# Gated recurrence in a hybrid encoder layer: per-head gate work ordered by halves of the tokens

**Profile.** How to read it: one execution, slowest core, us unless ns; L and a number is a source line. 1 busy time by engine, 2 the same in 40 slices (tenths; PEclk the granted TensorE clock), 3 DMA queues, 4 the chain that set the end, 5 groups by cost and what they waited for, 6 DMA issues and landing times.

```text
span 1362.3 us, 18948 instructions; the slowest of 8 cores (1354.0 to 1362.3 us)
## 1 busy us (share of the span) xinstructions
PE 1252.6 (92%) x7473; PEld 610.5 (45%) x7616; DVE 757.6 (56%) x1227; ACT 566.2 (42%) x1008; POOL 262.3 (19%) x245
## 2 busy tenths in 40 slices
PE   5999999897878688899999997888999999999997
PEld 2445555444444344444444443433444444444443
DVE  5750111357878752544455447776547557463588
ACT  3556777647585624722222225562230210213222
POOL 0016340041514230044444431000000000000000
PEclk9999999998979889999999999998999999999999
DMA  9701040011020430864434328207143312230022
GB/s 193 222 1 55 29 64 2 0 17 24 9 32 8 83 81 5 160 119 76 79 66 76 72 85 199 56 2 107 17 62 45 50 32 31 34 60 0 32 97 119
DMA packets 43373, 85.16 MB, mean 63 GB/s; under 512 B 2706, under 2 KB 25618, under 8 KB 42260
## 3 DMA queue, kind: packets, MB, share of 16 engines
q0 software_dynamic: 30480, 39.85, 20.8%
q1 hardware_dynamic: 12804, 44.09, 9.8%
HBM read 110.67 MB, written 13.11 MB: 91 GB/s over the span
## 4 chain that ended last, share of the span: by engine, by line
PE 74%; DVE 12%; ACT 8%; issue 3%; DMA 2%; POOL 1%; SPq 0%; DVEq 0%; POOLq 0%; ACTq 0%
PE pp L1060 15%; PE pp L1049 15%; PE pp L1010 12%; PE pp L1015 6%; PE pp L831 5%; ACT big L1070 4%; PE pp L754 3%; PE pp L723 3%; PE pp L766 2%; DVE big L1351 2%; PE pp L751 2%; PE pp L828 2%; DVE big L1447 2%; PE pp L727 2%; ACT big L1164 2%
## 5 line engine op out<-in xcount | busy, mean ns | idle before, releaser
L1070 ACT ACTIVATE big<-pp 128x512 f32<-128x512 f32 (+5 forms) x614 | 388.7, 652 | 679.8 <-PE pp L1049 266.5
L1351 DVE TENSOR_TENSOR big<-pp,big 128x512 f32<-128x512 f32 (+2 forms) x496 | 322.2, 656 | 329.5 <-ACT big L1070 155.7
L1049 PE MATMUL pp<-big 128*128 128x512 bf16 x1002 | 224.0, 381 | 1.3 <-issue 0.2
L1060 PE MATMUL pp<-big 128*128 128x512 bf16 x1003 | 221.5, 379 | 1.1
L1010 PE MATMUL pp<-big 128*128 128x512 bf16 x752 | 179.9, 379 | 2.2 <-ACT big L1070 1.4
L1060 PEld LDWEIGHTS pp<-big 128*128 128x128 bf16 x1024 | 100.3, 98 | 121.3 <-issue 0.8
L1049 PEld LDWEIGHTS pp<-big 128*128 128x128 bf16 x1024 | 100.2, 98 | 118.9 <-issue 1.7
L831 PE MATMUL pp<-big 128*128 128x512 bf16 x491 | 123.6, 400 | 10.3 <-ACT big L1070 8.4
L1010 PEld LDWEIGHTS pp<-big 128*128 128x128 bf16 x768 | 75.1, 98 | 91.7 <-issue 1.3
L1015 PE MATMUL pp<-big 128*128 128x512 bf16 x376 | 97.5, 379 | 0.4
L170 POOL DMA_DIRECT2D big<-w_ff x16 | 13.1, 821 | 378.8 <-PE pp L1049 165.0
(11 more groups left out here) (114 smaller groups left out, 1229.5 us busy)
## 6 DMA issues: line engine op xcount, KB each, us to landing
big<-x SPq DMA_DIRECT2D x32, 512.0 KB, 10.4
big<-w_ff POOLq DMA_DIRECT2D x16, 1024.0 KB, 11.0
y<-big SPq DMA_DIRECT2D x25, 512.0 KB, 2.6
big<-w_mg POOLq DMA_DIRECT2D x8, 768.0 KB, 11.0
big<-y SPq DMA_DIRECT2D x9, 512.0 KB, 17.0
big<-w_hgs POOLq DMA_DIRECT2D x16, 256.0 KB, 5.2
big<-nab SPq DMA_DIRECT2D x8, 448.0 KB, 3.6
big<-w_na POOLq DMA_DIRECT2D x3, 1024.0 KB, 13.2
```

Of the source, the lines that this page charges most:

```text
L1049: pe.go(e.matmul(out=bk, lhsT=w1[g % 2][:, kc, fb * 128:(fb + 1) * 128], rhs=x1T[:, kc, tb * 512:(tb + 1) * 512], start=(kc == 0), stop=(k ...
L1060: pe.go(e.matmul(out=bk, lhsT=hT[g_ % 3][:, fb, i * 128:(i + 1) * 128], rhs=w2[g_ % 3][:, fb, hf * 512:(hf + 1) * 512], start=(g_ == g and ...
L1070: act.go(e.activation(out=out, in_=in_, func=func, scale=scale), s)
L1351: dve.go(e.tensor_tensor(out=out, in0=in0, in1=in1, op=op), s)
```

**Starting point.**

| | before |
|---|---|
| median of 2 runs | 1361.6 us (1360.46 to 1362.73) |
| the profiled execution, its time | 1363.3 us |
| its span on the slowest core | 1362.3 us (cores 1354.0 to 1362.3) |
| PE busy | 1252.6 us, 92% |
| DVE busy | 757.6 us, 56% |
| ACT busy | 566.2 us, 42% |
| POOL busy | 262.3 us, 19% |
| 270 to 330 us: PE, DVE, ACT busy, granted clock | 52.81, 40.62, 34.31 us, 0.94 |
| 330 to 390 us | 47.57, 48.00, 39.05 us, 0.89 |
| 390 to 450 us | 49.40, 48.11, 39.25 us, 0.88 |
| 450 to 540 us | 74.95, 42.07, 41.02 us, 0.92 |

**Computes.**

```python
def gates(fpre, lb):
    f = lb + (1.0 - lb) * jax.nn.sigmoid(fpre)
    k = (1.0 - lb) * jax.nn.sigmoid(-fpre)
    return k, jnp.log(f)                      # 4 heads of 128, 2048 tokens

def step(state, inp):                         # one chunk of 64 tokens
    qt, kt, vt, gt = inp
    b = jnp.cumsum(gt, axis=2)
    ...                                       # a = masked, decayed q k^T
    o = a @ vt + (qt * jnp.exp(b)) @ state
    state = jnp.exp(b_last) * state + (kt * jnp.exp(b_last - b))^T @ vt
    return state, o

o = hgrn2_scan(q, k_f, v, g_f) + flip(hgrn2_scan(flip(q), flip(k_b), flip(v), flip(g_b)))
```

**Change tried.** The halves of a head are worked through in the order in which the state tiles ask for them: (d, j) = (0, 0), (1, 1), (1, 0), (0, 1). Semaphores count in this order. The decays are copied per half, four copies a head instead of two, the last two behind the first state copies. The first two transposes of a head wait for two key halves, not four. The last key half, its exponential and the exponentials of the last two halves come after the seam, behind the rest of the head before. The backward gates and the queries are projected in the order 2, 3, 0, 1.

```diff
+        HALVES = [(0, 0), (1, 1), (1, 0), (0, 1)]
+        def half_no(h, d, j):
+            return 4 * h + HALVES.index((d, j)) + 1
+        def half_done(kind, h, j):
+            return max(hg_index(kind, h, 2 * j), hg_index(kind, h, 2 * j + 1)) + 1
...
-                f, g = four(HGF, h + 1), four(HGB, h + 1)
+                f, g = four(HGF, h + 1), [("p", HGB, h + 1, n) for n in (2, 3, 0, 1)]
...
-            head = [("KV", 0), q[0], ("yT", 2), ("KV", 1), ("KV", 2), q[1], ("yT", 3), q[2], q[3], ("KV", 3)]
+            head = [("KV", 0), q[2], ("yT", 2), ("KV", 1), ("KV", 2), q[3], ("yT", 3), q[0], q[1], ("KV", 3)]
...
# pool_program
-            def hg_eT(h, d):
-                pool.wait_ge(a_E, 2 * (2 * h + d) + 2)
+            def hg_eT(h, d, j):
+                pool.wait_ge(a_E, half_no(h, d, j))
                 pool.wait_ge(g_S, 16 * (h - 1))
+                t = j if d == 0 else 1 - j
...
-                pool.go(e.tensor_copy(out=eT[h % 2][d].rearrange("p (c o) -> p c o", o=1), in_=src), g_eT)
+                pool.go(e.tensor_copy(out=eT[h % 2][d][:, 16 * t:16 * t + 16].rearrange("p (c o) -> p c o", o=1),
+                                      in_=src[:, 16 * t:16 * t + 16, :]), g_eT)
...
+                    if k == 0:
+                        hg_eT(h, 1, 0)
+                        hg_eT(h, 0, 1)
...
-                    hg_eT(h + 1, 0)
-                    hg_eT(h + 1, 1)
+                    hg_eT(h + 1, 0, 0)
+                    hg_eT(h + 1, 1, 1)
# pe_program, hg_T
-                pe.wait_ge(v_kt, 4 * h + 4)
+                for d, j in ((0, b // 2), (1, 1 - b // 2)):
+                    pe.wait_ge(v_kt, half_no(h, d, j))
# act_program, head 0
-            hg_X(0, 1, 1)
-            hg_E(0, 1, 0)
-            hg_E(0, 1, 1)
+            hg_X(0, 0, 1)
+            hg_E(0, 0, 1)
             hg_ktok(0, 0)
             for h in range(4):
                 if h >= 1:
                     hg_sq(h - 1, 3)
                     hg_rms(h - 1, 3)
+                    hg_X(h, 0, 1)
+                    hg_E(h, 1, 0)
+                    hg_E(h, 0, 1)
...
-                    hg_X(h + 1, 0, 1)
+                    hg_X(h + 1, 1, 1)
                     hg_sq(h, 1)
                     hg_rms(h, 1)
+                    hg_E(h + 1, 0, 0)
+                    hg_E(h + 1, 1, 1)
                     hg_X(h + 1, 1, 0)
-                    hg_E(h + 1, 0, 0)
-                    hg_X(h + 1, 1, 1)
                     hg_sq(h, 2)
                     hg_rms(h, 2)
                     hg_ktok(h + 1, 0)
-                    hg_E(h + 1, 0, 1)
-                    hg_E(h + 1, 1, 0)
                     hg_ktok(h + 1, 1)
-                    hg_E(h + 1, 1, 1)
# dve_program
-            hg_scan(0, 0, 0)
-            hg_scan(0, 0, 1)
-            hg_kt(0, 0, 0)
-            hg_scan(0, 1, 0)
-            hg_kt(0, 0, 1)
-            hg_scan(0, 1, 1)
-            hg_kt(0, 1, 0)
-            hg_kt(0, 1, 1)
+            for k, (d, j) in enumerate(HALVES):
+                hg_scan(0, d, j)
+                if k >= 1:
+                    hg_kt(0, *HALVES[k - 1])
+            hg_kt(0, 0, 1)
...
                     if h >= 1 and s == 0:
                         hg_on(h - 1, 3)
+                        hg_kt(h, 0, 1)
...
                     if more and m == 4:
                         hg_kt(h + 1, 0, 0)
-                        hg_scan(h + 1, 1, 1)
+                        hg_scan(h + 1, 0, 1)
                     if m == 5:
                         hg_y(h, 0)
                         if more:
-                            hg_kt(h + 1, 0, 1)
+                            hg_kt(h + 1, 1, 1)
                         hg_on(h, 1)
-                        if more:
-                            hg_kt(h + 1, 1, 0)
                     if m == 6:
                         hg_y(h, 1)
                     if more and m == 7:
-                        hg_kt(h + 1, 1, 1)
+                        hg_kt(h + 1, 1, 0)
                 hg_on(h, 2)
```

More of the change, by code:

```diff
@@ L437, in build_program @@
         v_order = [x for n in range(8) for x in (n, 15 - n)]
-        hg_first = four(HGF, 0) + four(HGB, 0) + [("p", "v", 0, n) for n in v_order[:10]]
+        hg_first = four(HGF, 0) + [("p", HGB, 0, n) for n in (2, 3, 0, 1)] + [("p", "v", 0, n) for n in v_order[:10]]
         hg_groups = hg_first + [x for h in range(4) for x in hg_alpha(h) + hg_beta(h) if x[0] == "p"]
@@ L613, in pool_program @@
             pool.go(e.memset(scanm.rearrange("p (c s) -> p c s", c=16)[:, :, 0:1], 0.0), g_scm)
-            hg_eT(0, 0)
-            hg_eT(0, 1)
+            hg_eT(0, 0, 0)
+            hg_eT(0, 1, 1)
             for h in range(4):
@@ L631, in pool_program @@
                         pool.wait_ge(v_R, 62 * h + 2 * (4 * k + n - 1) + d + 1)
-                        pool.wait_ge(g_eT, 2 * h + d + 1)
+                        pool.wait_ge(g_eT, half_no(h, d, k // 4 if d == 0 else 1 - k // 4))
                         r0 = (4 * k) % 8
@@ L1144, in hg_evict @@
                     act.wait_ge(v_qt, 4 * h)
-                    act.wait_ge(v_kt, 4 * h + 4)
+                    act.wait_ge(v_kt, half_no(h, 1, n // 2))
                     copy(Q(q32, n), bk, a_hge, func=AF.Silu)
@@ L1150, in hg_evict @@
                 elif kind == HGF:
-                    act.wait_ge(v_kt, 4 * (h - 1) + 2)
+                    act.wait_ge(v_kt, 4 * h)
                     copy(Q(sF[0], n), bk, a_hge, func=AF.Sigmoid)
@@ L1161, in hg_G @@
                 act.wait_ge(a_lb, 1)
-                act.wait_ge(v_qt, 4 * (h - 1) + 2 * d + 2)
-                act.wait_ge(g_eT, 2 * (h - 1) + d + 1)
+                act.wait_ge(v_qt, 4 * h)
+                act.wait_ge(g_eT, 4 * h)
                 act.go(e.activation(out=Q(GI[d], qr), in_=Q(sF[d], qr), func=AF.Ln, bias=lbv[:, col:col + 1],
@@ L1167, in hg_X @@
             def hg_X(h, d, j):
-                n = 2 * (2 * h + d) + j
-                act.wait_ge(v_I, n + 1)
-                act.wait_ge(v_kt, n)
+                n = half_no(h, d, j)
+                act.wait_ge(v_I, n)
+                act.wait_ge(v_kt, n - 1)
                 copy(Xh, H2(GI[d], j), a_X, func=AF.Exp, scale=-1.0)
             def hg_E(h, d, j):
-                act.wait_ge(v_I, 2 * (2 * h + d) + j + 1)
+                act.wait_ge(v_I, half_no(h, d, j))
                 copy(H2(GI[d], j), H2(GI[d], j), a_E, func=AF.Exp)
@@ L1201, in act_program @@
                 hg_evict(HGF, 0, n)
-            for n in range(4):
+            for n in (2, 3, 0, 1):
                 hg_evict(HGB, 0, n)
             for k in range(10):
[L1205 to L1216, removed]
+                if k < 4:
+                    d, j = HALVES[k]
+                    hg_G(0, d, 2 * j)
+                    hg_G(0, d, 2 * j + 1)
+                elif k in (4, 6, 8):
+                    hg_X(0, *HALVES[(k - 4) // 2])
+                else:
+                    hg_E(0, *HALVES[(k - 5) // 2])
                 hg_evict("v", 0, v_order[k])
-            hg_X(0, 1, 1)
-            hg_E(0, 1, 0)
-            hg_E(0, 1, 1)
+            hg_X(0, 0, 1)
+            hg_E(0, 0, 1)
             hg_ktok(0, 0)
@@ L1231, in act_program @@
                 if h < 3:
-                    for d in range(2):
-                        for qr in range(4):
+                    for d, j in HALVES:
+                        for qr in (2 * j, 2 * j + 1):
                             hg_G(h + 1, d, qr)
@@ L1407, in hg_scan @@
                 for q in range(2):
-                    dve.wait_ge(a_G, 4 * (2 * h + d) + 2 * j + q + 1)
+                    dve.wait_ge(a_G, 2 * half_no(h, d, j) + q - 1)
                     x = GI[d][:, j * 1024 + q * 512:j * 1024 + q * 512 + 512]
@@ L1415, in hg_kt @@
             def hg_kt(h, d, j):
-                dve.wait_ge(a_X, 2 * (2 * h + d) + j + 1)
-                dve.wait_ge(a_hge, hg_index(HGF if d == 0 else HGB, h, 2 * j + 1) + 1)
+                dve.wait_ge(a_X, half_no(h, d, j))
+                dve.wait_ge(a_hge, half_done(HGF if d == 0 else HGB, h, j))
                 dve.go(e.scalar_tensor_tensor(out=H2(kt[h % 2][d], j), in0=H2(sF[d], j), scalar=1.0, in1=Xh,
@@ L1422, in hg_qt @@
             def hg_qt(h, d, j):
-                dve.wait_ge(a_E, 2 * (2 * h + d) + j + 1)
-                dve.wait_ge(a_hge, hg_index(HGQ, h, 2 * j + 1) + 1)
+                dve.wait_ge(a_E, half_no(h, d, j))
+                dve.wait_ge(a_hge, half_done(HGQ, h, j))
                 dve.wait_ge(p_o, 8 * (h - 1))
@@ L1444, in hg_states @@
                         else:
-                            dve.wait_ge(g_eT, 2 * h + d + 1)
+                            t = (o - 1) // 16
+                            dve.wait_ge(g_eT, half_no(h, d, t if d == 0 else 1 - t))
                             dve.wait_ge(v_R, 62 * h + 2 * (o - 1) + d + 1)
@@ L1496, in dve_program @@
                     if more and m in (1, 2):
-                        hg_scan(h + 1, 0, m - 1)
+                        hg_scan(h + 1, *HALVES[m - 1])
```

**Predicted.** TensorE was taken to hold the path in the recurrence, its waits at the seams being what could go. 4.8 us (head 0) plus 6.9 (three seams) made 11.7 off 1361.6, say 1350 us, 8 in 10 between 1342 and 1358.

**Effect.** New time over old: 0.9939, so faster.

The changed kernel takes 1355.0 us (median of 9 runs, 1352.7 to 1356.5) against 1363.2 us for the kernel before (8 runs). The ratio is 0.9939, 95% interval 0.9927 to 0.995: 8.2 us faster, within 2%.

What follows compares the result with a forecast made beforehand.

Steps and rivals of the forecast that it cites:

- Head 0: At head 0's start, transposes asking for two key halves instead of four let the first state products start 4.8 us earlier.
- a lost clock level: In head 0, the rest of the 6.14 us from transposes to state products was read as TensorE's clock lowered by the gap.
- The seams' first part: At heads 1 to 3, the transposes' 0.89 us wait goes and the mask ahead comes earlier: 1.6 us together.
- The seams' second part: Behind each seam the state chain no longer stops 1.66 us for decays; only part carries on, 2.3 us net with the first part.
- four small copies: On GpSimd, the only addition the prediction named: four small copies per head, with no work removed.
- the later stages merely shift: The stages after the recurrence are TensorE's and only move earlier, with no gain or loss of their own.
- The sum: Over the whole kernel, 4.8 us at head 0 plus 6.9 at three seams: 11.7 us off 1361.6.

**Why the prediction held, and which of its terms missed.**

The change was forecast at 1350 us, 8 times in 10 between 1342 and 1358, and no change beyond 2%. Measured were 1355.0 us against 1363.2 before, ratio 0.9939 (0.9927 to 0.995). The main cause of the 8.2 us is that the first key transposes of each head ask for two key halves instead of four: in head 0 that ends a wait of 3.88 us of TensorE, and with it a fall of its clock. In the profiled executions the first state products of head 0 came 5.6 us earlier on the mean of the eight cores (the mean core below), and from there to those of head 3 another 4.5 us went. Of these 10.1 us, runs that put single waits back account for 4.5 (head 0) and 2.1 (the three other seams); the rest is read from the traces. "Seam" is the passage from one head to the next.

- Head 0, where the first state products were to start 4.8 us earlier because the transposes no longer wait for the last key halves: right. With head 0 alone waiting for all four halves again the kernel took 1361.9 us instead of 1355.0, and the mean core was 4.9 us longer in the profiled execution (5.8 over all of them); TensorE then idled 3.79 us before the transposes, and the 16 matmuls behind took 5.30 us instead of 3.62. The forecast's reading that this surplus is a lost clock level was right as well: the granted clock over 15 us was 0.89 with the gap and 1.00 without. The Trainium skill, TensorE: Matmul & The Clock Gate, on the clock gate in its Part 1, has two levels, 1.2 and 2.4 GHz, the lower one for an idle engine; the trace agrees with that here.
- The seams' first part, forecast 1.6 us each from earlier transposes and one key half fewer in the mask phase: right. From a head's masked products to the next transposes it is 25.1 us before and 23.1 after, of which 0.3 is lost again because ScalarE's copy of the transposes stands behind the squares and norm of the output before: 1.7 net. With the transposes waiting for a third half, 2.1 us of the gain were lost over three seams; that the remainder comes from the mask phase is not shown by a run. The Trainium skill, TensorE: Matmul & The Clock Gate, under Architectural detail, calls ScalarE's and VectorE's queues strictly first in, first out; the trace agrees, as the copy starts at 388.50, right behind the norm of 388.06, though its transposes had started at 386.79.
- The seams' second part is the step that missed: that the state chain on VectorE "no longer stops for the decays, 1.66 us", and that a part of this carries on, which with the first part made 2.3 us net a seam or 6.9 in all. Measured were 1.5 a seam, 4.5 in all: the second part gave nothing. From the state products to the masked products heads 1 and 2 took 30.95 us each before and 31.4 and 31.0 after. The stop did go, but the chain's second group of eight states starts 5.68 us after the first products, both before (401.04 to 406.72) and after (390.53 to 396.21). The normalised output block `on(3)` of the head before has one buffer and waits 1.13 us for the transposes that empty it, which stand behind a projection on TensorE, and then the key half takes 1.27 us. With that key half moved behind the second group in two heads the kernel took 1352.3 us and the mean core was 2.2 us shorter, but the group itself started only 0.5 and 0.15 us earlier: by the trace the output block's wait holds the rest, and no run moved that projection. With the backward decays made late again the stop came back (1.25 us), and the second group started just 0.2 us later in two heads, though 1.3 later in head 3, where its key half took 2.32 us.
- That four small copies are added per head on GpSimd was a slip: it is four instead of two, 8 more in the whole kernel (253 against 245 instructions). Nothing hangs on it.
- That the later stages merely shift: right in sum (818.4 us from the memory scores to the end, 817.9 before), but a wait was overlooked. The load of the memory tokens hangs on the last key half of head 3; it now starts behind 2 MB of other weights, lands in 13.0 instead of 4.9 us, and TensorE waits 1.9 to 5.5 us for it. It costs little: with the weights issued later no core waited for it, the kernel took 1353.0 us, 0.9931 (0.9913 to 0.9949), the mean core was 1.5 us shorter, and on core 3 4.2 us of waiting for the state chain stood in its place of 5.5.
- The sum, 11.7 us off, was made for one core, and set against 1361.6, a median of two executions where eight give 1363.2; so 1.6 of the 5.0 us by which the result lies above 1350 come from the starting time. The mean core gained 9.8 us in the profiled executions and the slowest 7.5, since the cores spread further (1343.4 to 1354.8 against 1354.0 to 1362.3).

Three things stay open: which part of the seams' 4.5 us comes from the mask phase, why the granted clock fell less often with the late decays (15.6 us at the lower level against 27.2), and whether the late decays and the later key half add up, which was not tried.

**What to carry to other kernels.**

When a wait is split into halves, price each freed wait by what ends the next one: a stop in a chain is worth little where another engine's output gates the same place (here 1.66 us of stop went and the next group of states started no sooner), and the instant to compare is that of the next shared step, not the stop. A wait for "all of it" at a stage's start is worth splitting where the engine behind it idles long enough to lose its clock, as the loss is then larger than the gap (here 4.5 to 4.9 us for a gap of 3.8). Look for transfers whose start is tied to the event that moves, and for what is issued ahead of them then.

**What the runs showed of the hardware.**

A load of two times 512 KB landed in 3.1 to 6.8 us with the DMA engines free of `w_mkv`, and in 9.0 to 13.5 us when 2 MB had been issued some 7 us before it on another queue. When it was issued about together with them, its first half took 3.5 to 7.3 us and its second 12.0 to 16.2.

The eight cores of one kernel, with the same program, differ by up to 4 us in a stretch of 140 us, and the time goes with how long their clock is lowered: 137.1 us with 10 us at the lower level and 141.0 us with 23 us, in the kernel with late decays. Moving one exponential on ScalarE left TensorE 11.6 us less at the lower level in that stretch (15.6 against 27.2), an estimated 2.9 us at the 0.25 us that each goes with among those cores; the stop in the state chain that the edit was aimed at is 1.25 us at a seam. That the edit caused the difference in clock was not tested.
